# The inverse norm of the removal keys as a power on GpSimd in a streaming encoder step

**Trace summary.** The page is one execution under the profiler, slowest core; times in us unless marked ns, Lnnn a source line. Parts: engine busy times, 40 slices in busy tenths (PEclk is TensorE's granted clock), DMA queues, the critical chain, the costliest instruction groups (busy, mean ns, idle before and its releaser), DMA issues.

```text
span 1082.4 us, 17414 instructions; the slowest of 8 cores (1069.1 to 1082.4 us)
## 1 busy us (share of the span) xinstructions
PE 1027.1 (95%) x7518; PEld 825.6 (76%) x7518; DVE 605.3 (56%) x665; ACT 518.6 (48%) x609; POOL 78.4 (7%) x90
## 2 busy tenths in 40 slices
PE   6999999999999989899999998789999999989997
PEld 5888888888888788677778776578877877767875
DVE  4332323232221475754553573289888889777885
ACT  5232323232211443553435253477777777866773
POOL 0000000000000220132212141000000000000000
PEclk9999999999999999989997999799999999999999
DMA  6323232323222244120111044469999999767993
GB/s 214 117 78 137 78 117 78 117 78 117 78 93 102 78 139 126 62 101 20 42 52 57 13 143 152 168 219 332 346 347 324 340 342 349 260 233 283 332 339 130
DMA packets 28091, 182.16 MB, mean 168 GB/s; under 512 B 4151, under 2 KB 4935, under 8 KB 6894
## 3 DMA queue, kind: packets, MB, share of 16 engines
q1 hardware_dynamic: 28014, 181.04, 48.6%
HBM read 179.17 MB, written 1.86 MB: 167 GB/s over the span
## 4 chain that ended last, share of the span: by engine, by line
PE 79%; DVE 8%; ACT 6%; issue 4%; DMA 3%; SPq 0%; ACTq 0%; DVEq 0%
PE ps L526 63%; DVE w_lo L495 4%; ACT w_hi L479 3%; PE ps L1832 2%; DMA raw<-in_panels 1%; DMA x<-in_panels 1%; PE ps L536 1%; PE ps L1814 1%; PE ps L781 1%; PE ps L1823 1%; PE ps L1462 1%; ACT junk L630 1%; PE ps L1422 1%; PE ps L2393 1%; PE ps L657 1%
## 5 line engine op out<-in xcount | busy, mean ns | idle before, releaser
L495 DVE TENSOR_TENSOR w_lo<-raw,w_hi 128x2048 fp32r<-128x2048 f32 (+1 forms) x95 | 199.0, 2106 | 135.1 <-ACT w_hi L479 135.0
L479 ACT ACTIVATE w_hi<-raw 128x2048 fp32r<-128x2048 f32 (+1 forms) x96 | 165.3, 1734 | 185.3 <-PE ps L526 183.2
L526 PE MATMUL ps<-act_hi,w_hi 128*128 128x512 f32 (+2 forms) x504 | 191.1, 379 | 5.8 <-DVE act_lo L671 4.1
L526 PE MATMUL ps<-act_lo,w_hi 128*128 128x512 f32 (+2 forms) x504 | 188.4, 374 | 0.0
L526 PE MATMUL ps<-act_hi,w_lo 128*128 128x512 f32 (+2 forms) x504 | 188.4, 374 | 0.0
L495 DVE TENSOR_TENSOR w_lo<-act_memory,w_hi 128x2048 fp32r<-128x2048 f32 x56 | 126.5, 2286 | 14.9 <-ACT w_hi L479 14.9
L526 PEld LDWEIGHTS ps<-act_hi,w_hi 128*128 128x128 f32 x504 | 96.9, 192 | 24.5 <-issue 7.5
L526 PE MATMUL ps<-w_hi,m_hi 128*128 128x512 f32 x272 | 110.2, 405 | 3.5 <-DVE w_lo L495 3.5
L526 PEld LDWEIGHTS ps<-act_hi,w_lo 128*128 128x128 f32 x504 | 96.9, 192 | 16.4
L526 PEld LDWEIGHTS ps<-act_lo,w_hi 128*128 128x128 f32 x504 | 97.0, 192 | 16.2 <-issue 0.5
L526 PE MATMUL ps<-w_lo,m_hi 128*128 128x512 f32 x272 | 107.1, 394 | 0.0
(11 more groups left out here) (342 smaller groups left out, 1514.9 us busy)
## 6 DMA issues: line engine op xcount, KB each, us to landing
raw<-in_panels SPq DMA_DIRECT2D x87, 1024.0 KB, 6.5
act_memory<-in_panels SPq DMA_DIRECT2D x56, 1024.0 KB, 10.2
x<-in_panels SPq DMA_DIRECT2D x18, 1024.0 KB, 10.0
x<-in_x SPq DMA_DIRECT2D x4, 512.0 KB, 8.5
k_cache<-in_k_cache SPq DMA_DIRECT2D x2, 1024.0 KB, 6.2
v_cache<-in_v_cache SPq DMA_DIRECT2D x2, 1024.0 KB, 8.2
consts<-in_consts SPq DMA_DIRECT2D x1, 928.0 KB, 7.4
g_post<-in_norm_g SPq DMA_DIRECT2D x1, 512.0 KB, 12.7
```

The source lines that it names most:

```text
L479: ins = act.activation(half_of(hi[hi_slot(i)][:, :], half), half_of(raw_slots[raw_slot(i)], half), ACT.Copy)
L495: ins = dve.tensor_tensor(half_of(lo[slot][:, :], half), half_of(raw_slots[raw_slot(i)], half), half_of(hi[slot][:, :], half).bitcast(F32) ...
L526: mm = pe.matmul(out, left[a], right[b], start=(first and n == 0), stop=(last and n == 2))
```

**Old kernel.**

- time, median of 3 runs: 1086.97 us
- profiled execution: 1084.15 us, span 1082.4 us on the slowest core
- PE busy: 1027.1 us (95%)
- DVE busy: 605.3 us (56%)
- ACT busy: 518.6 us (48%)
- POOL busy: 78.4 us (7%), 90 instructions
- chain that ended last: PE 79%, DVE 8%, ACT 6%, issue 4%, DMA 3%

**Computes.**

```python
w_log = -jax.nn.softplus(-(rw_w0 + jnp.tanh(dw) @ rw_w2).astype(f32)) - 0.5
decay = jnp.exp(-jnp.exp(w_log))
a = jax.nn.sigmoid((rw_a0 + da @ rw_a2).astype(f32))
g = (jax.nn.sigmoid(dg) @ rw_g2).astype(f32)
kk = rh(kx * rw_kk.astype(f32))
kk = kk / jnp.maximum(jnp.linalg.norm(kk, axis=-1, keepdims=True), 1e-12)
k_mod = rh(kx * (1.0 + (a - 1.0) * rw_ka.astype(f32)))
s_fin, y = rwkv7_scan(s0, r_h, rh(decay), k_mod, v_h, -kk, kk * rh(a))
...
def rwkv7_scan(s0, r, w, k, v, a_, b_):
    def step(s, inp):
        r_t, w_t, k_t, v_t, a_t, b_t = inp
        sa = jnp.einsum('bhij,bhj->bhi', s, a_t)
        s = s * w_t[:, :, None, :] + sa[..., :, None] * b_t[:, :, None, :] + v_t[..., :, None] * k_t[:, :, None, :]
        return s, jnp.einsum('bhij,bhj->bhi', s, r_t)
```

**Modification.** ScalarE's `log` and `inverse` steps are gone. GpSimd makes the inverse as one `tensor_tensor` with `ALU.pow`, whose second operand is a column of -0.5 broadcast over 128x512. For block 0 it stands ahead of `lt2`; in bodies 0 to 2 it stands after `lt4` and ahead of `lt5`. ScalarE changes tables at other places.

```diff
--- before.py
+++ after.py
@@ -87,9 +87,9 @@
         lo1""".split(),
 }
 RW_ACT = {
-    "first": "tanh_w+ kk_sq+ sig_w+ sig_a+ p+ p_inv+ log+ inverse+".split(),
-    "main": """tanh_w+ tanh_g+! t_first b_tok k_tok y12 v_tok a_tok sig_w+ sig_a+ G y13 kk_sq+ y14 p+ p_inv+ y15 log+
-        y16 inverse+ gate+! W u0 u1""".split(),
+    "first": "tanh_w+ kk_sq+ sig_w+ sig_a+ p+ p_inv+".split(),
+    "main": """tanh_w+ tanh_g+! t_first b_tok k_tok y12 v_tok a_tok sig_w+ sig_a+ G y13 kk_sq+ y14 p+ p_inv+ y15
+        y16 gate+! W u0 u1""".split(),
     "last": """t_first b_tok k_tok y12 v_tok a_tok G y13 y14 y15 y16 W u0 u1 yt0 y_sq0 yt1 y_log0 y_inverse0 y_sq1
         y_log1 y_inverse1 hi0 hi1""".split(),
 }
@@ -101,8 +101,8 @@
         U W KV WS0 YB0 BU0 WS1 YB1 YA0 BU1 mean0 YA1 var0 mean1 var1""".split(),
 }
 RW_POOL = {
-    "first": "lt2a+ lt2+".split(),
-    "main": "lt3a lt3 lt4a lt4 lt5a lt5 lt6a lt6 rk+! lt2a+ lt2+".split(),
+    "first": "inverse+ lt2a+ lt2+".split(),
+    "main": "lt3a lt3 lt4a lt4 inverse+ lt5a lt5 lt6a lt6 rk+! lt2a+ lt2+".split(),
     "last": "lt3a lt3 lt4a lt4 lt5a lt5 lt6a lt6 beta beta_gate gain_gate".split(),
 }
 
@@ -1627,7 +1627,7 @@
         step(dve.tensor_copy(p_end[X % 2][:, :], t2[:, :, HEAD]), "p_end", X)
 
     def dve_abar(dve, X, step):
-        dve.wait_ge(s_rwa, A["inverse", X])
+        dve.wait_ge(s_rwp, L["inverse", X])
         step(dve.tensor_tensor(t6, t6, t7, ALU.mult), "kk", X)
         dve.wait_ge(s_rwd, V["kk", X])
         step(dve.scalar_tensor_tensor(out=chunked(ar[X % 2][:, :, 0, :]), in0=chunked(F4(t6)), scalar=-1.0,
@@ -1671,13 +1671,11 @@
         step(act.activation(t2[:, :, 1:], t1.rearrange("p (n c) -> p n c", n=8), ACT.Exp, scale=-1.0), "p", X)
         step(act.activation(t3, t1, ACT.Exp), "p_inv", X)
 
-    def act_log(act, X, step):
-        act.wait_ge(s_rwd, V["floor", X])
-        step(act.activation(t7, t7, ACT.Ln), "log", X)
-
-    def act_inverse(act, X, step):
-        act.wait_ge(s_rwa, A["log", X])
-        step(act.activation(t7, t7, ACT.Exp, scale=-0.5), "inverse", X)
+    def pool_inverse(pool, X, step):
+        if X:
+            pool.wait_ge(s_rwp, L["inverse", X] - 1)
+        pool.wait_ge(s_rwd, V["floor", X])
+        step(pool.tensor_tensor(t7, t7, eps[:, 4:5].broadcast_to([P, TOK]), ALU.pow), "inverse", X)
 
     def pe_lora_wa(pe, X, step):
         pe.wait_ge(s_rwa, A["tanh_w", X])
@@ -2066,23 +2064,23 @@
         act_chain_columns(act, 3, 0)
         act_sigmoid(act, 0, step, 0)
         act_sigmoid(act, 0, step, 1)
-        table(act, LN_EXP)
         act_decays(act, 0, step)
-        act_log(act, 0, step)
-        act_inverse(act, 0, step)
         act_chain_columns(act, 3, 1)
         upto(E0 + 5)
         for c in range(2):
             act_chain_columns(act, 4, c)
         upto(E0 + 6)
         act_gain_rows(act)
+        table(act, LN_EXP)
         act_forget_functions(act)
+        table(act, TANH_EXP)
         for X in range(TT):
             step = stepper(s_rwa, RW_ACT, X)
             more, own_next = X < OWN, X + 1 == OWN
             point = POINTS * X
+            if not more:
+                table(act, LN_EXP)
             if more:
-                table(act, TANH_EXP)
                 act_tanh_w(act, X + 1, step)
             if own_next:
                 act_tanh_g(act, X + 1, step)
@@ -2112,13 +2109,9 @@
             act_beside(act, upto, point + 6)
             act_y1(act, X, step, 5)
             act_beside(act, upto, point + 7)
-            if more:
-                act_log(act, X + 1, step)
             act_beside(act, upto, point + 8)
             act_y1(act, X, step, 6)
             act_beside(act, upto, point + 9)
-            if more:
-                act_inverse(act, X + 1, step)
             act_beside(act, upto, point + 10)
             if own_next:
                 act_gate(act, X + 1, step)
@@ -2330,11 +2323,14 @@
     def pool_mixer(pool):
         pool_streams(pool)
         step = stepper(s_rwp, RW_POOL, -1)
+        pool_inverse(pool, 0, step)
         pool_lt(pool, 0, step, 2)
         for X in range(TT):
             step = stepper(s_rwp, RW_POOL, X)
             for lv in (3, 4, 5, 6):
                 pool_lt(pool, X, step, lv)
+                if lv == 4 and X < OWN:
+                    pool_inverse(pool, X + 1, step)
             if X + 1 == OWN:
                 pool_rk(pool, X + 1, step)
             if X < OWN:
@@ -2744,6 +2740,7 @@
         pool.memset(eps[:, 0:1], RMS_EPS)
         pool.memset(eps[:, 1:2], 0.0)
         pool.memset(eps[:, 2:3], GN_EPS)
+        pool.memset(eps[:, 4:5], -0.5)
         pool.memset(eps[:, 3:4], LN_EPS).then_inc(s_const, 1)
         pool.wait_ge(s_const, 2)
         pool.affine_select(out=ident[:, :], in_=ident[:, :], compare_op=ALU.not_equal, fill=1.0,
```

**Outcome.** New time over old: 1.306, so slower.

The change made the kernel slower: 1416.59 us median against 1086.91 us, a ratio of 1.306 (95% interval 1.303 to 1.309), or about 330 us more. I had forecast 1124 us, and the range ended at 1176.

A forecast was written before the change was run, and what follows sets the result against it. TensorE, running its blocks in a fixed order, was taken to set the pace in the mixer's bodies. 3 x (9 + 2.2 + 1.5) = 38, less 2, plus 1 gave +37 us, so 1124 us, range 1094 to 1176.

The forecast's parts named there:

- the term for the power's own duration: In each of three bodies, GpSimd's power ahead of lt5 was guessed at 5 to 15 us, taken as 9.
- The path in the bodies: In three bodies the power delays lt5, so TensorE's level 5 starts the power's time plus 2.2 us late; lt6 stays hidden.
- The slack before the bodies: Before the bodies the first power only eats slack, some 8 us; 1 us was added for the start.
- The clock after a pause: After each TensorE stall in the three bodies, a granted clock of 0.50 was to cost 1.5 us.
- What the change removed: ScalarE's log and exponential, off the path, and four table loads of 1.28 us: 2 us credited for all.
- The other side: In the bodies, a power as fast as a product, 1.28 us: +8.5 us, 1095 us; within 2% had chance 0.28.

**Why the prediction was wrong: the power took 82 us, not 9.**

**The main cause.** One GpSimd power of 128x512 float32 takes 82.25 us, and there are four. Each stands on GpSimd ahead of something that TensorE needs, so TensorE waited 84.6 us in each of three bodies and 74.8 us before them: 328.7 us, against a measured loss of 330 us. With a product in the power's place, and nothing else changed but its constant, the kernel took 1094.93 us instead of 1416.59.

**The step that failed.** It was the term for the power's own duration. I multiplied a plain product of 128x512 on GpSimd, 1.28 us, by seven and took 9 us, with 5 to 15 as the spread. No row bore that factor. Like for like, with the broadcast column, a product took 1.04 us and a power 81.92 on an idle GpSimd: 79 times. The error entered three times in full, 3 x (82.25 - 9) = 220 us, and the power before the bodies cost 74.8 us where I had put 1. Together that is 294 us, and the distance from 1124 to 1417 is 293. Since no row had the price, the range should have reached much further up.

**The path in the bodies was read rightly.** I said that the power stands ahead of the mask lt5, which level 5 on TensorE needs, so that each of three bodies loses the power's time and 2.2 us for lt5. With the measured 82.2 us that is 84.4; 84.6 was measured. The next mask, lt6, and VectorE's use of the inverse followed in the bodies without a wait for the power, as I had said. The order of GpSimd's queue showed it: before, lt5 was made from 473 us on, and VectorE's floor, the input of the power, which now had to come first, ended at 484.86 us, 0.2 us ahead of level 5. The place alone had a price too: with the product in place TensorE waited 12.9 us in three bodies, with the product after lt6 not at all for this mask, and the two kernels took 1094.93 and 1083.15 us.

**The slack before the bodies.** For the first power I estimated 8 us of slack, and 1 us for what exceeds it. The first power ran 82.3 us and TensorE waited 74.8, so the slack was about 7.5 us. It would nearly have swallowed a power of 9 us; one of 82 leaves a fourth stall, which the sum did not have.

**The clock after a pause.** I put 1.5 us on each stall. The granted clock stood at 0.50, 1.2 GHz, in the pause, and the three blocks behind it took 2.2 us more than their like a few microseconds later. TensorE's busy time, as the median of the eight cores, grew from 1023.0 to 1029.9 us. These 7 us are 2% of the loss: a small part, mis-sized by 0.7 us a stall.

**What the change removed.** I credited 2 us for ScalarE's eight activations, a logarithm and an exponential for each of four blocks, and four table loads. With a product in the power's place, and that product put after lt6, the kernel was 0.3% faster than before, some 3 us. The term was small, as I had it: ScalarE was 48% busy, and of the six table loads in and just ahead of the three bodies only one stood in the chain that ended last.

**The other side.** I said that a power as fast as a product would give 1095 us. The kernel with that product took 1094.93 us. The hit is closer than its terms: I had 3.5 us a body without any clock, 4.3 were measured, with a kernel before of 1085.04 us instead of 1086.97. The condition, a power that fast, never came.

**Would a better place have saved it?** Hardly. With the power after lt6 the kernel took 1381.95 us in a single execution: the four stalls came to 290 us instead of 329, and the last of them, 76 us, was for another GpSimd product (rk) that had to queue behind the power. In the kernel before, 9.5 to 13.2 us lay between the floor and VectorE's use of the inverse, and no place between them hides 82 us.

**What to carry to other kernels.**

Before moving an operation to an engine, have its duration there from a row of that very operation; a product's row says nothing on a power's. If there is none, run it once on that engine while it idles, which here cost the kernel nothing measurable, and until then give the range the width of the ignorance. Then compare it with the window between the operand's last writer and its first reader, and look at what stands behind it in the same queue.

**What the runs showed of the hardware.**

- A float32 power on GpSimd cost 0.159 us a column here, 10.54 us for 64 columns and 81.92 us for 512. With 256 columns it took 42.66 us on 64 partitions and 42.08 us on 128, so half the partitions saved nothing.
- The time did not hang on the values or on what the other engines did. Core 3, whose tokens are real in all blocks, and core 4, whose first three blocks are padding, both had four powers between 82.227 and 82.317 us, with TensorE and VectorE standing still for most of them; beside a working VectorE and TensorE in the first feed-forward block a power took 81.92 us.
- A product of 128x512 by a broadcast column took 1.04 us on GpSimd. The Trainium skill, "GPSIMD Engine Reference", section "Elementwise — side-by-side cycle accounting", has about 2.6 cycles per element for two inputs; at 1.2 GHz I estimate 1.11 us for 512 from that, and the trace roughly agrees.
- The same page of the Trainium skill, section "Instruction dispatch", says that each of the eight cores serves its own sixteen partitions of every instruction. The near equal times of 64 and 128 partitions, 42.66 and 42.08 us, agree with it.
- A pause of TensorE of 4.9 us, with the product ahead of lt5, already brought slow blocks behind it: over about 4 us from its end the granted clock was 0.58, and six matmuls of a projection took 2.85 us, six like them soon after 1.60, and the same six in the kernel before 1.58.
